# Low weight parts in the raw slots, and one activation at the top of every expert pass

## The chip, the core and the metric

The kernel runs on one core of a Trainium2 chip. Times are device microseconds (us) of one execution. TensorE (PE) multiplies, VectorE (DVE) and ScalarE (ACT) work on elements, GpSimd (POOL) does a small part of a convolution, and SyncE (SP) issues the loads. Of three runs of the kernel before, the median is 1819.68 us (1819.37 to 1820.93).

## The reference

The input is 256 tokens of width 1024. Two residual layers follow, then a final RMSNorm. What matters here is the expert part of the second layer, since it takes 70% of the time:

```python
def moe_swiglu(h, w_router, w_gate, w_up, w_down):
    logits = (t @ w_router).astype(jnp.float32)
    top_vals, top_idx = lax.top_k(logits, TOP_K)          # 2 of 8 experts per token
    gates = jax.nn.softmax(top_vals, axis=-1)
    ...
    for e in range(N_EXPERTS):
        out = out + combine[:, e:e + 1] * swiglu(t, w_gate[e], w_up[e], w_down[e])
# swiglu(h, g, u, d) = (silu(h @ g) * (h @ u)) @ d, with g, u: 1024 x 3584 and d: 3584 x 1024, float32
```

The first layer (two kinds of attention and a dense SwiGLU of width 2816) and the attention and convolution part of the second layer come before it.

## The kernel before

All weights come from memory once, as 399 units of 1 MiB (128 partitions x 2048 floats). Every float32 product is made of three: each weight unit is split into a high part, rounded to the multiplier's format, and a low part, the rest. A unit goes through four hands, in order of its number g:

1. SP loads it into a slot of `raw` (6 slots, `load_half`, line 365). The load of unit g waits for `lo_done` of unit g - 6 (line 367): the slot is free when DVE has read it.
2. ACT copies it into a slot of `whi` (3 slots, `hi`, line 477, the copy is line 483). That waits until PE is done with unit g - 3 (`pe_half`, line 481).
3. DVE writes raw minus high into a slot of `wlo` (3 slots, `lo`, line 777, the subtraction is line 780).
4. PE multiplies with both (lines 1259 to 1261 in the layers, 1617 to 1632 for the experts) and counts `pe_half` up.

An expert pass is 42 units: seven rounds of four (two units of the gate matrix, two of the up matrix), then 14 of the down matrix. Tokens are gathered, so how much PE does depends on how many tokens chose the expert. The kernel has four classes (0 to 3, read from `cls_i` at the top of a pass). In class 0, eight matmuls of 512 columns make a unit (lines 1617 and 1632), in class 1 twelve (line 1620 too), in class 2 twenty. Passes 0, 2, 5, 6 and 7 are of class 0 with the data of this case, pass 1 is of class 1, and passes 3 and 4 are of class 2.

What each engine does in a round is written out unit by unit in program order. In a round of class 0, ACT copies the gate sums of the folded token tile to `e_raw` (line 721), does the high copy of the unit three ahead (line 483), copies the turned product of the round before to `ea_hi` (line 746), does another high copy, and then applies Silu to the folded sums (line 739). PE meanwhile does the up units, and between them the fold of `e_raw` (line 1676). It may start the next round's first unit only when the Silu is done (`e_silu`, waited for at line 1642), since that frees the PSUM bank. The transposes of the product (line 1694) stand behind the second unit of the next round, and line 721 waits for them.

The loads of function tables into ACT (ACT_TABLE_LOAD) are written nowhere: the compiler puts one ahead of an activation wherever, by its reading of the branches, the needed set may not be the one in place. Passes 0 to 6 are a loop with branches on the class, pass 7 is written out behind it.

SP's queue is in the order of the units. Besides weights it holds the small loads of each layer; the load of the router and its gain waits for `od_lo` (line 404), with the units behind it.

Of the kernel before, what the change touches and what calls it, by code (L numbers as in the profile page):

```python
# [27 lines left out]
ACT = mybir.ActivationFunctionType  # L28
# [6 lines left out]
P = 128  # L35
# [3 lines left out]
KD = D // P  # L39
# [21 lines left out]
POOL_BLOCK = 3  # L61
TAP_RING = 8
ACT_TAPS = (1, 4, 9, 15, 21, 27, TAPS)
RAW = 6
RING = 3
HALF = 2048
FFC = D_FF // C
# [51 lines left out]
def trunk(nc, w, out):  # L119

    ctx = ExitStack()
    with ctx:
        def sb(name, shape, dt=F32, at=ctx):
            return at.enter_context(nc.sbuf_tensor(name, shape, dt))
# [2 lines left out]
            return ctx.enter_context(nc.semaphore(name))  # L127


        raw = sb("raw", [P, RAW, HALF])  # L130
        whi = sb("whi", [P, RING, HALF], F32R)
        wlo = sb("wlo", [P, RING, HALF], F32R)
        x = sb("x", [P, T, D])
        kept = sb("kept", [P, K_KEPT])
        gains_row = sb("gains_row", [4 * KD, P])
# [221 lines left out]
        def gm(j, u):  # L357
            return j * JOB + (G_MOE + u)
# [5 lines left out]
        def _(sp_):  # L364
            def load_half(g, s, src, k):
                if not isinstance(g, int) or g >= RAW:
                    sp_.wait_ge(lo_done, g - (RAW - 1))
                    if not isinstance(g, int):
                        sp_.sem_inc(S["load_turn"], 1)
                sp_.dma_start(cols_view(raw[:, s, :], k), src).then_inc(raw_in[s], 16)  # L370
# [79 lines left out]
        def class_of(eng, e):  # L450
            return eng.value_load(cls_i[0:1, bass.ds(e, 1)], min_val=0, max_val=3)
# [16 lines left out]
        def _(act):  # L468
# [5 lines left out]
                ins.then_inc(S["act_chain"], 1)  # L474
                act.wait_ge(S["act_chain"], chain[0])

            def hi(g, s, landed):

                act.wait_ge(raw_in[s], landed)
                if not isinstance(g, int) or g >= RING:  # L480
                    act.wait_ge(pe_half, g - (RING - 1))
                r = (s % RING)
                act.copy(whi[:, r, :], raw[:, s, :]).then_inc(hi_done, 1)  # L483

            def hi_static(g):
                hi(g, g % RAW, 16 * (g // RAW + 1))

            def norm_std(n):

# [209 lines left out]
            def step(j, u, cls, whole, last):  # L699
# [28 lines left out]
                    for h in range(2):  # L728
                        act.copy(y_hi[0][:, h * C:(h + 1) * C], ps[:, Y_BANK[0][h], :]).then_inc(S["y_hi_s"], 1)
                if not last or u + RING < JOB:  # L730
                    hi(gm(j, u + RING), (G_MOE + u + RING) % RAW, 16 * (JOB // RAW) * j + 16 * ((G_MOE + u + RING) // RAW + 1))
                if u < 4 * EC and q == 2:
                    with act.If(whole < 1):
                        with act.If(cls > 1):
# [21 lines left out]
                gathered(0, r)  # L756

            def expert(j, last):
                cls, whole = class_of(act, j), whole_of(act, j)
                for u in range(JOB):  # L760
                    step(j, u, cls, whole, last)
# [6 lines left out]
        def _(dve):  # L768
# [5 lines left out]
                ins.then_inc(S["dve_chain"], 1)  # L774
                dve.wait_ge(S["dve_chain"], chain[0])

            def lo(g, s):
                dve.wait_ge(hi_done, g + 1)
                r = s % RING
                dve.tensor_tensor(wlo[:, r, :], raw[:, s, :], whi[:, r, :].bitcast(F32),  # L780
                                  ALU.subtract).then_inc(lo_done, 1)

            def lo_static(g):
                lo(g, g % RAW)

            def norm_rs(n):

# [347 lines left out]
            def step(j, u, cls, last):  # L1135
# [21 lines left out]
                                                ALU.subtract)  # L1157
                    ins.then_inc(S["y_lo_s"], 1)
                if not last or u + RING < JOB:
                    lo(gm(j, u + RING), (G_MOE + u + RING) % RAW)  # L1160
                if u % 4 == 1 and 4 < u <= 4 * EC + 1:
                    b0 = 0 if c == EC else 4
                    blk = slice(4 * c - 4, 4 * c)
# [92 lines left out]
        def _(pe):  # L1256
# [10 lines left out]
                pe.matmul(dst, a_hi, b_hi, start=start, stop=False)  # L1267
                return pe.matmul(dst, a_hi, b_lo, start=False, stop=stop)

            def half_cols(g, r, a_hi, a_lo, k0, kn, banks, wd, start, stop, rows, packed=False,  # L1270
                          between=None):

                pe.wait_ge(lo_done, g + 1)
                bh, bl = cols_view(whi[:, r, :], kn), cols_view(wlo[:, r, :], kn)
                for t, rs in enumerate(rows):
                    if t and between:
                        between()
                    for k in range(kn):
                        last = product(ps[:, banks[t], 0:wd], a_hi[:, k0 + k, rs], a_lo[:, k0 + k, rs], bh[:, k, :],
                                       bl[:, k, :], start and k == 0, stop and k == kn - 1, packed and t == 1)  # L1280
                last.then_inc(pe_half, 1)

            def half_rows(g, r, a_hi, a_lo, b0, banks, first, final, rows, packed=False):

                pe.wait_ge(lo_done, g + 1)
                bh, bl = cols_view(whi[:, r, :], 2), cols_view(wlo[:, r, :], 2)
# [38 lines left out]
            for g in range(G_IN, G_OUT):  # L1325
                n = g // 2
                if g % 2 == 0 and n >= 2:
                    pe.wait_ge(S["ip_ev"], T * (n - 1))
                half_cols(g, g % RING, e_hi, e_lo, g % 2 * 4, 4, (2 * (n % 2), 2 * (n % 2) + 1), C,
                          g % 2 == 0, g % 2 == 1, BOTH)  # L1330
            pe.wait_ge(S["cr_a"], 1)
            pe.wait_ge(S["cr_b"], 1)
# [109 lines left out]

            def out_half(g0, q, a_hi, a_lo, between=None):

                half_cols(g0 + q, (g0 + q) % RING, a_hi, a_lo, q // 2 * 4, 4, (q % 2 * 2, q % 2 * 2 + 1), C,
                          q < 2, q >= 2, BOTH, between=between)

            pe.wait_ge(S["mx_lo"], T)
# [15 lines left out]
            for g in range(G_FFN, G_DOWN):  # L1464
                q = g - G_FFN
                c = q // 4
                if q < 2:
                    pe.wait_ge(n_lo[1], 2 * (q + 1))
                if q < 4 * FFC:
                    up = q // 2 % 2  # L1470
                    if q % 4 == 0 and c:
                        pe.wait_ge(S["f_silu"], T * c)
                    if q % 4 == 2 and c:
                        pe.wait_ge(S["f_ufree"], T * c)
                    half_cols(g, g % RING, f_hi, f_lo, q % 2 * 4, 4, (2 * up, 2 * up + 1), C, q % 2 == 0, q % 2 == 1,
                              BOTH, between=(lambda: norm_turn(1, (2, 3))) if q == 0 else None)
                    if q % 4 == 1 and c:
                        f_turn(c - 1)
                else:
                    up = q - 4 * FFC  # L1480
                    pe.wait_ge(S["f_ufree" if up else "f_silu"], T * FFC)
                    half_cols(g, g % RING, f_hi, f_lo, 0, KD, (2 * up, 2 * up + 1), D_FF - FFC * C, True, True, BOTH)
                    if not up:
                        f_turn(FFC - 1)
            pe.wait_ge(S["f_silu"], T * (FFC + 1))
            NV = D_FF // 256
            for v in range(NV):
                g = G_DOWN + v
                c = v // 2
                pe.wait_ge(S["f_lo"], T * (c + 1))  # L1490
                half_rows(g, g % RING, fa_hi, fa_lo, 2 * v, ((0, 1), (6, 7)), v == 0, v == NV - 1, BOTH)
                if v == 0:
                    f_turn(FFC)
            norm_turn(2, (0, 1))
            for g in range(G_OIN, G_OOUT):
                q = g - G_OIN
                if q < 2:
                    pe.wait_ge(n_lo[2], 2 * (q + 1))
                n = q // 2
                if q % 2 == 0 and n >= 2:  # L1500
                    pe.wait_ge(S["oi_ev"], T * (n - 1))
                half_cols(g, g % RING, o_hi, o_lo, q % 2 * 4, 4, (2 * (n % 2), 2 * (n % 2) + 1), C, q % 2 == 0, q % 2 == 1,
                          BOTH, between=(lambda: norm_turn(2, (2, 3))) if q == 0 else None)
# [129 lines left out]
                last.then_inc(pe_half, 1)  # L1633

            def unit(j, u, cls):
                g, r = gm(j, u), (G_MOE + u) % RING
                if u < 4 * EC:
                    c, up = u // 4, u // 2 % 2
                    if u == 0:
# [5 lines left out]
                    bh, bl = cols_view(whi[:, r, :], 4), cols_view(wlo[:, r, :], 4)  # L1645

                    def cells(t):
                        rs = slice(t * P, (t + 1) * P)
# [4 lines left out]
                else:  # L1653
# [5 lines left out]
                    bh, bl = cols_view(whi[:, r, :], 2), cols_view(wlo[:, r, :], 2)  # L1659

                    def cells(t):
                        rs = slice(t * P, (t + 1) * P)
# [117 lines left out]
```

## Time and profile before

| | |
|---|---|
| median of 3 runs | 1819.68 us |
| profiled execution, its own time | 1820.81 us |
| its span | 1819.0 us |
| busy, share of the span | PE 90%, PEld (weight loads) 71%, ACT 69%, DVE 65%, POOL 2% |
| mean granted TensorE clock | 0.937 |
| weight subtraction, line 780 (DVE) | 399 times, 2.29 us |
| high copy, line 483 (ACT) | 399 times, 1.91 us |
| table loads put ahead of line 483 | 112 times, 1.28 us |
| weight load of 1 MiB, issue to landing | 4.8 to 5.5 us for most |
| memory traffic | 425.85 MB, 234 GB/s over the span |

A busy share is an average over parts with different limits. The expert passes run from 525.8 to 1801 us, and the views by stretch below tell them apart. "PEclk" is the TensorE clock that was granted, 1.0 being 2.4 GHz and 0.5 being 1.2 GHz. In a waits line the name left of the arrow waited for the one right of it.

### The profile page before, as it was taken

Reading aid. Unit: us, or ns where it says so; the run is one execution under the profiler, and the core shown is the slowest. Engines: PE = TensorE matmul, PEld = TensorE weight load, DVE = VectorE, ACT = ScalarE, POOL = GpSimd, SP = SyncE. Lnnn points to the kernel's source line nnn. Section 1 sums busy time; section 2 is a strip of 40 time slices with the busy share of each in tenths; the row PEclk is TensorE's granted clock in tenths of the full one; section 3 lists DMA queues with packets and bytes.
Section 4 is the critical chain, followed back from the end, with each engine's and each line's share of the span. In section 5 each row is a group of like instructions: output and inputs, shape, how many; then the busy total and the mean of one; then the engine's idle time right before and its main releaser. Section 6 shows DMA issues by size and latency. Waiting matters only on the chain.

```text
span 1819.0 us, 21669 instructions
## 1 busy us (share of the span) xinstructions
PE 1639.4 (90%) x7183; PEld 1295.9 (71%) x7184; DVE 1183.0 (65%) x971; ACT 1262.3 (69%) x1126; POOL 29.1 (2%) x35
## 2 busy tenths in 40 slices
PE   8989999997987799997799999999999779778777
PEld 6758888775766587776588788888887657556655
DVE  4644545469777688877685554555546678778667
ACT  5454443356468889878886774577646888987985
POOL 0000000005000000000000000000000000000000
PEclk9969999999888899998899999999999889889888
DMA  8502655460348799997896556656566879879884
GB/s 327 189 18 70 208 180 170 160 210 24 108 160 285 287 377 320 332 320 275 283 371 205 189 199 214 195 181 211 205 207 219 289 288 382 299 285 370 279 289 185
DMA packets 184409, 425.85 MB, mean 234 GB/s; under 512 B 8196, under 2 KB 11444, under 8 KB 184278
## 3 DMA queue, kind: packets, MB, share of 16 engines
q1 hardware_dynamic: 184278, 423.86, 66.6%
q8 instruction: 112, 1.84, 0.4%
q14 instruction: 19, 0.16, 0.0%
HBM read 422.77 MB, written 1.06 MB: 233 GB/s over the span
## 4 chain that ended last, share of the span: by engine, by line
PE 71%; ACT 11%; issue 11%; DVE 5%; ACTq 1%; DVEq 1%; DMA 0%; SPq 0%
PE ps L1617 14%; PE ps L1632 14%; PE ps L1261 6%; PE ps L1259 6%; PE ps L1260 6%; PE ps L1620 6%; PE ps L1629 4%; PE ps L1623 4%; ACT L483 3%; ACT whi L483 3%; PE ps L1694 2%; ACT L739 2%; DVE wlo L780 2%; PE ps L1301 1%; DVE cv L1013 1%
## 5 line engine op out<-in xcount | busy, mean ns | idle before, releaser
L780 DVE TENSOR_TENSOR wlo<-raw,whi 128x2048 fp32r<-128x2048 f32 x399 | 911.0, 2293 | 529.4 <-ACT whi L483 525.5
L483 ACT CAST whi<-raw 128x2048 fp32r<-128x2048 f32 x399 | 759.3, 1908 | 352.8 <-PE ps L1632 181.9
L1617 PE MATMUL ps<-whi,g_hi 128*128 128x512 f32 x896 | 304.6, 466 | 88.9 <-ACT e_a L739 85.2
L1617 PEld LDWEIGHTS ps<-whi,g_hi 128*128 128x128 f32 x896 | 182.0, 211 | 161.1 <-issue 102.0
L1632 PE MATMUL ps<-wlo,g_hi 128*128 128x512 f32 x896 | 268.1, 424 | 6.6 <-issue 5.8
L1632 PEld LDWEIGHTS ps<-wlo,g_hi 128*128 128x128 f32 x896 | 185.8, 208 | 56.6 <-issue 6.5
L1617 PE MATMUL ps<-whi,ea_hi 128*128 128x512 f32 x448 | 129.4, 412 | 21.0 <-ACT e_a L739 17.8
L483 ACT ACT_TABLE_LOAD x112 | 143.7, 1283 | 2.0
L1632 PE MATMUL ps<-wlo,ea_hi 128*128 128x512 f32 x448 | 127.5, 407 | 0.5
L1617 PEld LDWEIGHTS ps<-whi,ea_hi 128*128 128x128 f32 x448 | 82.8, 197 | 38.3 <-issue 16.0
L1632 PEld LDWEIGHTS ps<-wlo,ea_hi 128*128 128x128 f32 x448 | 87.0, 196 | 25.1 <-DVE wlo L780 4.2
L1620 PE MATMUL ps<-whi,g_lo 128*128 128x512 f32 x336 | 92.1, 395 | 0.0
L1620 PEld LDWEIGHTS ps<-whi,g_lo 128*128 128x128 f32 x336 | 63.1, 188 | 15.3
L1261 PE MATMUL ps<-whi,f_lo 128*128 128x512 f32 (+1 forms) x192 | 72.8, 379 | 0.0
L1259 PE MATMUL ps<-whi,f_hi 128*128 128x512 f32 (+1 forms) x192 | 72.3, 376 | 0.0
L1260 PE MATMUL ps<-wlo,f_hi 128*128 128x512 f32 (+1 forms) x192 | 72.1, 375 | 0.0
L1623 PE MATMUL ps<-whi,g_hi 128*128 128x512 f32 x224 | 61.3, 395 | 0.0
L1629 PE MATMUL ps<-wlo,g_hi 128*128 128x512 f32 x224 | 61.3, 395 | 0.0
L1676 PE MATMUL ps<-e_raw,kept 128*128 128x512 f32 x98 | 52.0, 613 | 8.8 <-DVE x L1200 8.8
L1694 PEld LDWEIGHTS ps<-kept,e_a 128*128 128x128 f32 x392 | 50.2, 191 | 3.1
L1694 PE MATMUL ps<-kept,e_a 128*128 128x128 f32 x392 | 51.6, 275 | 0.0
L1259 PE MATMUL ps<-whi,e_hi 128*128 128x512 f32 x128 | 51.2, 400 | 0.0
(306 smaller groups left out, 2187.5 us busy)
## 6 DMA issues: line engine op xcount, KB each, us to landing
raw<-in_od_exp_gate_dram SPq DMA_DIRECT2D x112, 1024.0 KB, 5.5
raw<-in_od_exp_up_dram SPq DMA_DIRECT2D x112, 1024.0 KB, 5.5
raw<-in_od_exp_down_dram SPq DMA_DIRECT2D x112, 1024.0 KB, 5.0
raw<-in_ev_w_in_dram SPq DMA_DIRECT2D x12, 1024.0 KB, 11.2
raw<-in_ev_ffn_gate_dram SPq DMA_DIRECT2D x11, 1024.0 KB, 5.0
raw<-in_ev_ffn_up_dram SPq DMA_DIRECT2D x11, 1024.0 KB, 5.1
raw<-in_ev_ffn_down_dram SPq DMA_DIRECT2D x11, 1024.0 KB, 4.8
raw<-in_od_w_in_dram SPq DMA_DIRECT2D x10, 1024.0 KB, 5.1
```

Source lines behind the costliest of these rows:

```text
L483: act.copy(whi[:, r, :], raw[:, s, :]).then_inc(hi_done, 1)
L780: dve.tensor_tensor(wlo[:, r, :], raw[:, s, :], whi[:, r, :].bitcast(F32), ALU.subtract).then_inc(lo_done, 1)
L1259: pe.matmul(dst, a_hi, b_hi, start=start, stop=False)
L1260: pe.matmul(dst, a_hi, b_lo, start=False, stop=False)
L1261: return pe.matmul(dst, a_lo, b_hi, start=False, stop=stop)
L1617: pe.matmul(dst, a_hi, b_hi, start=first, stop=False)
L1620: pe.matmul(dst, a_lo, b_hi, start=False, stop=False)
L1623: pe.matmul(dst, a_hi, b_hi, start=first, stop=False)
L1629: pe.matmul(dst, a_hi, b_lo, start=False, stop=final)
L1632: last = pe.matmul(dst, a_hi, b_lo, start=False, stop=final)
L1676: pe.matmul(ps[:, 6, :], kept[:, K_FOLD:K_FOLD + P], e_raw[:], start=True, stop=True).then_inc(S["e_tr"], 1)
L1694: last = pe.matmul(ps[:, (0 if c == EC - 1 else 4) + t, i * P:(i + 1) * P], e_a[:, t, i * P:(i + 1) * P], kept[:, K_FOLD:K_FOLD + P], star ...
```

## The change

It has two parts. First, `wlo` no longer has slots of its own: it lies on the same bytes as `raw`, now 7 slots, and DVE writes the low part over the raw data that it reads. PE reads it there, so the load of unit g waits until PE is done with unit g - 7 (`pe_half`) and no longer for DVE. `whi` keeps 3 slots. Together 10 slots of 8 KB per partition take the place of 12. Second, ACT runs one Silu of a 128x1 value at the top of `expert`, and writes it to a cell that nobody reads before the final norm sets it.

```diff
-RAW = 6
+RAW = 7
...
-        raw = sb("raw", [P, RAW, HALF])
+        with ExitStack() as loads:
+            raw = sb("raw", [P, RAW, HALF], F32, loads)
+        wlo = sb("wlo", [P, RAW, HALF], F32R)
         whi = sb("whi", [P, RING, HALF], F32R)
-        wlo = sb("wlo", [P, RING, HALF], F32R)
...
                 if not isinstance(g, int) or g >= RAW:
-                    sp_.wait_ge(lo_done, g - (RAW - 1))
+                    sp_.wait_ge(pe_half, g - (RAW - 1))
...
             def expert(j, last):
+                act.activation(std[:, NORMS, 0:1], eps[:], ACT.Silu)
                 cls, whole = class_of(act, j), whole_of(act, j)
...
-            def lo(g, s):
+            def lo(g, s, r):
                 dve.wait_ge(hi_done, g + 1)
-                r = s % RING
-                dve.tensor_tensor(wlo[:, r, :], raw[:, s, :], whi[:, r, :].bitcast(F32),
+                dve.tensor_tensor(wlo[:, s, :], raw[:, s, :], whi[:, r, :].bitcast(F32),
                                   ALU.subtract).then_inc(lo_done, 1)
...
-                bh, bl = cols_view(whi[:, r, :], kn), cols_view(wlo[:, r, :], kn)
+                bh, bl = cols_view(whi[:, r, :], kn), cols_view(wlo[:, s, :], kn)
```

The remaining lines of the diff hand the two slot numbers, of the high part (r) and of the raw and low one (s), to the functions that need them.

ACT's instructions in a round of the expert loop, from the copy of the gate sums on; before, with the branches of all classes in a row:

```order
L721 COPY e_raw<-ps 128x512
L719 UNCONDITIONAL_BRANCH
L481 REGISTER_ALU
L483 ACT_TABLE_LOAD
L483 CAST whi<-raw 128x2048
L742 COMPARE_AND_BRANCH
L743 REGISTER_ALU
```

and the same place now:

```order
L721 COPY e_raw<-ps 128x512
L719 UNCONDITIONAL_BRANCH
L482 REGISTER_ALU
L483 CAST whi<-raw 128x2048
L743 COMPARE_AND_BRANCH
L744 REGISTER_ALU
```

The table load ahead of the high copy is gone. A few instructions on, at the Silu of the same round (line 739 before, 740 now), it read:

```order
L738 REGISTER_ALU
L739 ACT_TABLE_LOAD
L739 ACTIVATE e_a<-ps 128x512
L737 UNCONDITIONAL_BRANCH
L481 REGISTER_ALU
L483 ACT_TABLE_LOAD
L483 CAST whi<-raw 128x2048
```

and now:

```order
L739 REGISTER_ALU
L740 ACTIVATE e_a<-ps 128x512
L738 UNCONDITIONAL_BRANCH
L482 REGISTER_ALU
L483 CAST whi<-raw 128x2048
```

Both table loads there are gone too, the one ahead of the Silu and the one behind it. In the whole program of ACT, 100 table loads stood before and 17 stand now; the expert loop has none left, and one stands ahead of it, at the first new activation. On the other engines no compute instruction moves.

SP's queue where the experts' loads begin, before:

```order
L370 DMA raw<-in_od_exp_gate_dram 128x4x512 [waits lo_done]
L405 DMA gain_row<-in_od_norm_ffn_dram 128x1024 [waits od_lo]
L406 DMA router<-in_od_router_dram 128x8x8
L370 DMA raw<-in_od_exp_gate_dram 128x4x512 [waits lo_done]
L370 DMA raw<-in_od_exp_up_dram 128x4x512 [waits lo_done] x2
L370 DMA raw<-in_od_exp_gate_dram 128x4x512 [waits lo_done] x2
```

and now:

```order
L371 DMA raw<-in_od_exp_gate_dram 128x4x512 [waits pe_half]
L406 DMA gain_row<-in_od_norm_ffn_dram 128x1024 [waits od_lo]
L407 DMA router<-in_od_router_dram 128x8x8
L371 DMA raw<-in_od_exp_gate_dram 128x4x512 [waits pe_half]
L371 DMA raw<-in_od_exp_up_dram 128x4x512 [waits pe_half] x2
L371 DMA raw<-in_od_exp_gate_dram 128x4x512 [waits pe_half] x2
L371 DMA raw<-in_od_exp_up_dram 128x4x512 [waits pe_half]
```

One more unit stands ahead of the loop, and every load waits for PE in place of DVE.

## Rows read from the trace of the kernel before

**Rows 1.** Stretches of the class 0 passes: start:end, length, busy us, PEclk, DMA share, GB/s

```profile
525.77:663.91 138.14, 115.53 (x479) 90.57 (x479) 101.36 (x65) 120.68 (x94) 0.00 (x0) 0.89 0.80 286
...
sum 693.24, PE 572.46 PEld 443.80 DVE 522.19 ACT 605.66 POOL 0.00; mean PE 114.49 PEld 88.76 DVE 104.44 ACT 121.13 POOL 0.00
```

**Rows 2.** The same view: pass 1, pass 3, pass 2's rounds and its down part

```profile
663.91:803.09 139.18, 135.12 (x605) 106.92 (x605) 108.03 (x69) 118.21 (x87) 0.00 (x0) 0.99 0.93 329
941.95:1163.60 221.65, 221.65 (x1010) 179.07 (x1011) 118.33 (x83) 138.75 (x116) 0.00 (x0) 1.00 0.63 213
803.09:907.04 103.95, 81.21 (x311) 61.66 (x310) 75.07 (x53) 90.84 (x72) 0.00 (x0) 0.87 0.82 285
907.04:941.95 34.91, 34.30 (x168) 28.61 (x169) 31.08 (x17) 32.39 (x26) 0.00 (x0) 0.96 0.97 368
```

**Rows 3.** Waits of PE: who waited for whom, us in total, times, longest

```profile
PE ps L1617 <- ACT e_a L739: 103.0, 31, 3.9
```

**Rows 4.** Timeline of PE in pass 2: start, length, instructions [idle before <-releaser]

```profile
832.02 2.07 PE L1617 MATMUL ps<-whi,g_hi 128*128 128x512 f32 x4 [2.72 <-ACT e_a L739]
...
837.21 1.05 PE L1694 MATMUL ps<-kept,e_a 128*128 128x128 f32 x8
...
839.04 1.09 PE L1632 MATMUL ps<-wlo,g_hi 128*128 128x512 f32 x4
839.97 1.02 PE L1676 MATMUL ps<-e_raw,kept 128*128 128x512 f32 x2
...
846.42 2.07 PE L1617 MATMUL ps<-whi,g_hi 128*128 128x512 f32 x4 [3.57 <-ACT e_a L739]
...
852.81 1.05 PE L1694 MATMUL ps<-kept,e_a 128*128 128x128 f32 x8
```

**Rows 5.** Timeline of ACT in the same round

```profile
838.30 0.59 ACT L721 COPY e_raw<-ps 128x512 f32<-128x512 f32 x1 [0.38 <-PE ps L1694]
...
840.20 1.90 ACT L483 CAST whi<-raw 128x2048 fp32r<-128x2048 f32 x1
842.01 0.58 ACT L746 CAST ea_hi<-ps 128x512 fp32r<-128x512 f32 x1
842.49 1.90 ACT L483 CAST whi<-raw 128x2048 fp32r<-128x2048 f32 x1
844.40 1.28 ACT L739 ACT_TABLE_LOAD   x1
845.70 0.60 ACT L739 ACTIVATE e_a<-ps 128x512 f32<-128x512 f32 x1
```

**Rows 6.** Granted clock in two stretches, one behind a long wait, one behind a short one

```profile
846.00:849.00 3.00, 2.58 (x6) 2.10 (x7) 1.56 (x2) 2.97 (x3) 0.00 (x0) 0.50 0.95 348
1538.00:1540.00 2.00, 2.00 (x9) 1.40 (x8) 2.00 (x4) 1.97 (x3) 0.00 (x0) 1.00 1.06 388
```

**Rows 7.** Timeline of PE: the short wait, and the start of pass 1's down part

```profile
1537.56 1.12 PE L1676 MATMUL ps<-e_raw,kept 128*128 128x512 f32 x2 [1.37 <-DVE x L1200]
...
756.17 1.80 PE L1617 MATMUL ps<-whi,ea_hi 128*128 128x512 f32 x4 [3.16 <-DVE ea_lo L1171]
```

**Rows 8.** Timeline of ACT in pass 1: the Silu of two rounds in a row

```profile
711.85 0.60 ACT L718 ACTIVATE e_a<-ps 128x512 f32<-128x512 f32 x1
...
724.30 0.60 ACT L718 ACTIVATE e_a<-ps 128x512 f32<-128x512 f32 x1
```

**Rows 9.** A stretch in which loads are always under way (columns as in rows 1)

```profile
635.00:680.00 45.00, 44.25 (x215) 36.55 (x214) 38.73 (x24) 39.73 (x32) 0.00 (x0) 1.00 1.02 378
```

**Rows 10.** DMA issues of the page: size of each, median us from issue to landing

```profile
raw<-in_od_exp_gate_dram SPq DMA_DIRECT2D x112, 1024.0 KB, 5.5
```

**Rows 11.** The page's group of low subtractions: count, busy us, mean ns, idle before

```profile
L780 DVE TENSOR_TENSOR wlo<-raw,whi 128x2048 fp32r<-128x2048 f32 x399 | 911.0, 2293 | 529.4 <-ACT whi L483 525.5
```

**Rows 12.** Two multiplications or subtractions of DVE: ns min/median/max

```profile
L1171 DVE TENSOR_TENSOR ea_lo<-ps,ea_hi x21: 678/681/684, 692.5 to 1326.9; 128x512 fp32r<-128x512 f32 x21
...
L1145 DVE TENSOR_TENSOR e_a<-ps,e_a x56: 680/684/693, 540.7 to 1770.5; 128x512 f32<-128x512 f32 x56
```

More of the change, by code:

```diff
@@ L475, in link, with hi @@
                 act.wait_ge(S["act_chain"], chain[0])
-            def hi(g, s, landed):
+            def hi(g, s, r, landed):
                 act.wait_ge(raw_in[s], landed)
@@ L481, in hi @@
                     act.wait_ge(pe_half, g - (RING - 1))
-                r = (s % RING)
                 act.copy(whi[:, r, :], raw[:, s, :]).then_inc(hi_done, 1)
             def hi_static(g):
-                hi(g, g % RAW, 16 * (g // RAW + 1))
+                hi(g, g % RAW, g % RING, 16 * (g // RAW + 1))
             def norm_std(n):
@@ L730, in step @@
                 if not last or u + RING < JOB:
-                    hi(gm(j, u + RING), (G_MOE + u + RING) % RAW, 16 * (JOB // RAW) * j + 16 * ((G_MOE + u + RING) // RAW + 1))
+                    hi(gm(j, u + RING), (G_MOE + u + RING) % RAW, (G_MOE + u) % RING,
+                       16 * (JOB // RAW) * j + 16 * ((G_MOE + u + RING) // RAW + 1))
                 if u < 4 * EC and q == 2:
@@ L775, in link @@
                 dve.wait_ge(S["dve_chain"], chain[0])
-            def lo(g, s):
+            def lo(g, s, r):
                 dve.wait_ge(hi_done, g + 1)
-                r = s % RING
-                dve.tensor_tensor(wlo[:, r, :], raw[:, s, :], whi[:, r, :].bitcast(F32),
+                dve.tensor_tensor(wlo[:, s, :], raw[:, s, :], whi[:, r, :].bitcast(F32),
                                   ALU.subtract).then_inc(lo_done, 1)
             def lo_static(g):
-                lo(g, g % RAW)
+                lo(g, g % RAW, g % RING)
             def norm_rs(n):
@@ L1159, in step @@
                 if not last or u + RING < JOB:
-                    lo(gm(j, u + RING), (G_MOE + u + RING) % RAW)
+                    lo(gm(j, u + RING), (G_MOE + u + RING) % RAW, (G_MOE + u) % RING)
                 if u % 4 == 1 and 4 < u <= 4 * EC + 1:
@@ L1268, in product, with half_cols @@
                 return pe.matmul(dst, a_hi, b_lo, start=False, stop=stop)
-            def half_cols(g, r, a_hi, a_lo, k0, kn, banks, wd, start, stop, rows, packed=False,
+            def half_cols(g, r, s, a_hi, a_lo, k0, kn, banks, wd, start, stop, rows, packed=False,
                           between=None):
                 pe.wait_ge(lo_done, g + 1)
-                bh, bl = cols_view(whi[:, r, :], kn), cols_view(wlo[:, r, :], kn)
+                bh, bl = cols_view(whi[:, r, :], kn), cols_view(wlo[:, s, :], kn)
                 for t, rs in enumerate(rows):
@@ L1281, in half_cols, with half_rows @@
                 last.then_inc(pe_half, 1)
-            def half_rows(g, r, a_hi, a_lo, b0, banks, first, final, rows, packed=False):
+            def half_rows(g, r, s, a_hi, a_lo, b0, banks, first, final, rows, packed=False):
                 pe.wait_ge(lo_done, g + 1)
-                bh, bl = cols_view(whi[:, r, :], 2), cols_view(wlo[:, r, :], 2)
+                bh, bl = cols_view(whi[:, r, :], 2), cols_view(wlo[:, s, :], 2)
                 for t, rs in enumerate(rows):
@@ L1328, in _ @@
                     pe.wait_ge(S["ip_ev"], T * (n - 1))
-                half_cols(g, g % RING, e_hi, e_lo, g % 2 * 4, 4, (2 * (n % 2), 2 * (n % 2) + 1), C,
+                half_cols(g, g % RING, g % RAW, e_hi, e_lo, g % 2 * 4, 4, (2 * (n % 2), 2 * (n % 2) + 1), C,
                           g % 2 == 0, g % 2 == 1, BOTH)
@@ L1443, in out_half @@
             def out_half(g0, q, a_hi, a_lo, between=None):
-                half_cols(g0 + q, (g0 + q) % RING, a_hi, a_lo, q // 2 * 4, 4, (q % 2 * 2, q % 2 * 2 + 1), C,
+                half_cols(g0 + q, (g0 + q) % RING, (g0 + q) % RAW, a_hi, a_lo, q // 2 * 4, 4, (q % 2 * 2, q % 2 * 2 + 1), C,
                           q < 2, q >= 2, BOTH, between=between)
@@ L1474, in _ @@
                         pe.wait_ge(S["f_ufree"], T * c)
-                    half_cols(g, g % RING, f_hi, f_lo, q % 2 * 4, 4, (2 * up, 2 * up + 1), C, q % 2 == 0, q % 2 == 1,
+                    half_cols(g, g % RING, g % RAW, f_hi, f_lo, q % 2 * 4, 4, (2 * up, 2 * up + 1), C, q % 2 == 0, q % 2 == 1,
                               BOTH, between=(lambda: norm_turn(1, (2, 3))) if q == 0 else None)
@@ L1481, in _ @@
                     pe.wait_ge(S["f_ufree" if up else "f_silu"], T * FFC)
-                    half_cols(g, g % RING, f_hi, f_lo, 0, KD, (2 * up, 2 * up + 1), D_FF - FFC * C, True, True, BOTH)
+                    half_cols(g, g % RING, g % RAW, f_hi, f_lo, 0, KD, (2 * up, 2 * up + 1), D_FF - FFC * C, True, True, BOTH)
                     if not up:
@@ L1490, in _ @@
                 pe.wait_ge(S["f_lo"], T * (c + 1))
-                half_rows(g, g % RING, fa_hi, fa_lo, 2 * v, ((0, 1), (6, 7)), v == 0, v == NV - 1, BOTH)
+                half_rows(g, g % RING, g % RAW, fa_hi, fa_lo, 2 * v, ((0, 1), (6, 7)), v == 0, v == NV - 1, BOTH)
                 if v == 0:
@@ L1501, in _ @@
                     pe.wait_ge(S["oi_ev"], T * (n - 1))
-                half_cols(g, g % RING, o_hi, o_lo, q % 2 * 4, 4, (2 * (n % 2), 2 * (n % 2) + 1), C, q % 2 == 0, q % 2 == 1,
+                half_cols(g, g % RING, g % RAW, o_hi, o_lo, q % 2 * 4, 4, (2 * (n % 2), 2 * (n % 2) + 1), C, q % 2 == 0, q % 2 == 1,
                           BOTH, between=(lambda: norm_turn(2, (2, 3))) if q == 0 else None)
@@ L1635, in unit @@
             def unit(j, u, cls):
-                g, r = gm(j, u), (G_MOE + u) % RING
+                g, r, s = gm(j, u), (G_MOE + u) % RING, (G_MOE + u) % RAW
                 if u < 4 * EC:
@@ L1644, in unit @@
                         pe.wait_ge(S["e_ufree"], EC * j + c)
-                    bh, bl = cols_view(whi[:, r, :], 4), cols_view(wlo[:, r, :], 4)
+                    bh, bl = cols_view(whi[:, r, :], 4), cols_view(wlo[:, s, :], 4)
                     def cells(t):
@@ L1658, in unit @@
                     pe.wait_ge(S["e_lo"], EC * j + (max(v // 2 + 1, EC - 1) if v == 0 else v // 2 + 1))
-                    bh, bl = cols_view(whi[:, r, :], 2), cols_view(wlo[:, r, :], 2)
+                    bh, bl = cols_view(whi[:, r, :], 2), cols_view(wlo[:, s, :], 2)
                     def cells(t):
```

## The prediction, made before the changed kernel had run

> **What bounds the kernel now.** I read the stretches by expert pass first, then the waits of PE, then one round on PE and on ACT side by side, and last the stretches of the DMA.
>
> The five class 0 passes take 693.2 us together, 138.65 each, and PE is busy for 114.5 of them at a clock of about 0.89 [rows 1]. Pass 1 takes 139.2 us at 135.1 busy; pass 3 is PE from end to end, 221.65 of 221.65 us [rows 2], and pass 4 is like it. So the classes differ: in class 0 something else than PE sets the time. The waits name it: 31 times PE's first unit of a round waited for ACT's Silu, 103.0 us in all [rows 3]. In the round shown, ACT starts the copy of the gate sums at 838.30 and PE resumes at 846.42, after 3.57 us of idleness [rows 4, 5]. ACT does not idle in between: two high copies, two small ones, and two table loads of 1.28 us (one ahead of 840.20, one at 844.40). So the chain of a round is: PE's first two units and the transposes, then ACT's queue up to the Silu, then PE again.
>
> The wait costs twice. Behind it the granted clock is 0.50, the lower of the two levels, 1.2 GHz [rows 6], and PE needs 6.39 us (846.42 to 852.81) for the two units of the new round [rows 4]. At full clock four matmuls take 0.93 us (839.04 to 839.97, rows 4), so two units take 3.72.
>
> The DMA is the next limit. In the 45 us in which loads were always under way it moved 378 GB/s at a share of 1.02 [rows 9]: 2.77 us for 1 MiB, and 116.5 us for the 42 units of a pass. The rounds of pass 2 use it at 0.82, the down part at 0.97 and 368 GB/s [rows 2].
>
> **The activation at the top.** The compiler then knows the table set at every branch, and the order shows no table load left in the passes: 17 in the program in place of 100. A class 0 round had three. Two lie in the chain: copy to high copy is 1.90 us from start to start, high copy to Silu 3.21 [rows 5]. Without a table load a short copy is followed by a high copy after 0.48 (842.01 to 842.49), and a high copy by the next thing after 1.81 (840.20 to 842.01). So 1.42 and 1.40 go, 2.8 us a round. PE's wait of 3.57 shrinks to 0.75. The third, behind the Silu, is beside PE's next unit; it goes too and is worth nothing by itself.
>
> A table load costs ACT 1.28 us here plus 0.01 to 0.02 on either side [rows 5]. The Trainium skill (ScalarE: Activation LUTs, What ACT_TABLE_LOAD costs) adds about 1.38 us of drain to the load, 2.66 us for each switch. By that the chain would lose 5.3 us a round, more than PE's whole wait; the trace shows no such drain, and I go by its rows.
>
> Does the clock come back? Behind an idle time of 1.37 us [rows 7] it stayed 1.00 [rows 6]; 0.75 is shorter. With a full clock the round is 3.72 (two units) + 1.09 (transposes to ACT's copy, 837.21 to 838.30) + 8.12 - 2.8 (copy to PE's restart) = 10.1 us. PE's wait at the second round of pass 2 falls away as well.
>
> Pass 2 step by step. PE's first wait there is for DVE, late by one table load ahead of its high copy: an estimate of 1.0 for it and 2.0 for the slow clock behind it, from the speeds above. The second round's wait, 2.7 (832.02, rows 4). The other five take 15.0 each (832.02 to 907.04, rows 4 and 2) and go to 10.1: 24.5. The down part starts slow, 2.6 (two slow units less two fast ones) of its 34.9. Sum 32.8, so 138.9 goes to 106.1 by the engines alone. DVE has per round four subtractions at about 2.21 and 1.1 of small work, 9.9, just under 10.1, so there is nothing to spare below that.
>
> But 42 units at 106.1 are 2.53 us each, and memory gives one in 2.77. Over a pass the engines outrun it by 42 x 0.24 = 10 us. A pass that starts with all slots full (passes 0, 2 and 5, behind slow consumers) has four loads in advance, 4 x 2.53 - 5.5 of landing [rows 10] = 4.6 us, and ends at 111.5; passes 6 and 7 get the 116.5 of the DMA. Mean 113.5: the lower bound. If the clock stays at its lower level behind every wait, only the table loads go: 1.0 + 2.7 + 5 x 2.8 = 17.7, 121 us a pass: the upper bound of this case. The middle is 117.3; I take 118, since two queues that limit in turn lose a little at each handover. Five passes give 5 x 20.65 = 103 us.
>
> Pass 1: a round takes 12.45 us from Silu to Silu [rows 8], and ACT never idles in it (three table loads, 3.85 us). PE needs 48 matmuls at 0.233, 11.2, and 0.4 of transposes: 11.6. Five such rounds give 4.3. At the down part PE waited 3.16 for a product whose high copy stood late in ACT's queue [rows 7]; most of it and some slow clock behind it go: 3.7. Together 8. Passes 3 and 4: nothing, PE has no idle time. The stretch ahead of 525.77 us: its table loads stay, nothing.
>
> The eight new activations are 128x1; the nearest row, 0.60 for 128x512 [rows 5], bounds them at 4.8 us in all. They run beside PE's first units, behind which three high copies are ready: taken as 0.
>
> **The low part over the raw data.** DVE's subtraction keeps its shape. Does writing over its own operand slow it? L1145 writes over what it reads in 684 ns, L1171 elsewhere in 681 [rows 12]; they read one operand from PSUM, so that is near evidence, not proof. Taken as 0; bounds: 0 below, since nothing gets shorter, and the full 2.29 of a second pass above [rows 11], priced with the rivals.
>
> The load of unit g is now released when PE ends g - 7, and its high copy can start when PE ends g - 3: four units of PE's time to land. At 2.53 us that is 10.1 against 5.5 [rows 10]. Before, it was released by the subtraction of g - 6, which is done some 4 us behind PE's end of g - 9, with high copy possible six units later: 15.2 - 4 = 11.2. So the reserve in a running pass hardly shrinks, by about 1 us. Behind SP's waiting load stand only later loads. What does shrink is the store after a pause: 7 units in place of 9. Where PE takes over 2.77 a unit afterwards that is free; at pass 0 it may cost 2 x 2.77 = 5.5 once, and at least 0. I take 0, since there the four loads in advance are still ahead of PE, and keep 5.5 for the range.
>
> **Sum.** 103 + 8 = 111 us off the profiled execution: 1820.8 - 111 = 1709.8 (its span is 1.8 less). That execution lies 1.1 above the median of the runs, so 1708.5.
>
> **Rivals.**
> (B) The DMA does not get to its peak. PE now gives slots back in bursts, and a PE that waits gives none. For it: pass 1, loaded throughout, reached a share of 0.93 and 329 GB/s over its length. Against it: 368 in the down parts, whose bursts are just as uneven [rows 2]. At 329 the 44.0 MB of a pass take 134 us, at 368 120; the middle, 127, saves 5 x 11.8, and half of pass 1's 8: 63 us, 1756.5.
> The Trainium skill (HBM Reference, Specifications) gives about 358 GB/s as a core's share and about 425 for a core that streams alone. By the first a pass takes 123.0 us and the case lies between mine and B; by the second, 103.6, the DMA would bind nowhere. The trace has 378 [rows 9].
> (C) No change: the table loads go, but a round keeps its length because something else ends at the same time. For it: DVE waited 525.5 us for high copies in all [rows 11], so many things ride on one chain. Against it: ACT has no idle time between copy and Silu [rows 5]. 1819.
> (D) Slower: the subtraction over its own operand. DVE is busy 104.4 of 138.65 us in a class 0 pass [rows 1], so up to 34.2 / 42 = 0.8 us more per subtraction could hide at the old pace. From there, at over 3.1 us each, the kernel is slower than before. At twice 2.29, a class 0 pass takes 104.4 + 96.2 = 200.6, pass 1 204, passes 3 and 4 stay under PE's 221.65: 5 x 62 + 65 = 375 more, about 2195. Against it: rows 12.
>
> **How the numbers follow.** My case 0.71, from 1686 (113.5 a pass) to 1724 (121 a pass); B 0.21; C 0.04; D 0.04. The range takes my case nearly whole and B's near half: 1690 to 1756. A measurement here can tell about 0.2% (3.6 us) from no change. Faster: 0.71 + 0.21 = 0.92; same 0.04; slower 0.04.
>
> **What would show it.** ACT: 17 table loads executed, none of them in the passes, where 112 stood ahead of line 483 alone. PE's first unit of a round waits about 0.75 us for the Silu in place of 3.57, or for a high copy that itself waited for a DMA. The class 0 passes last 113 to 121 us at 360 to 380 GB/s, PEclk over 0.95 in their rounds. Passes 3 and 4 keep 221.65. Line 780 keeps 2.29 us; a longer one speaks for D. Idle times of ACT that end with a raw load at a DMA share well under 0.95 speak for B. I am wrong if class 0 passes stay above 124 us, or if the stretch ahead of 525.77 gets longer by more than 2 us.

## The result, and the profile after it

The changed kernel takes 1685.2 us (median of 4 runs, 1684.38 to 1687.94) against 1819.53 us of the kernel before on the same chip: 0.9263 of it, 95% interval 0.9247 to 0.9279. It is 134 us faster. The prediction had the sign and the mechanism, but 111 us, and its range ended at 1690, above the result.

The profiled execution has a span of 1686.1 us (1819.0 before). Here are the class 0 passes and, below the dots, passes 1 and 3 and the down part of pass 2, in the view by stretches (columns as in rows 1: start:end, length, busy us of PE, weight loads, DVE, ACT, POOL, granted clock, DMA share, GB/s):

```profile
525.77:634.51 108.74, 103.24 (x478) 81.08 (x479) 99.23 (x64) 91.05 (x73) 0.00 (x0) 1.00 0.99 371
765.82:878.88 113.06, 103.56 (x479) 80.88 (x478) 105.25 (x68) 95.84 (x76) 0.00 (x0) 1.00 1.01 380
1323.61:1438.96 115.35, 105.17 (x480) 81.69 (x478) 104.86 (x69) 96.81 (x78) 0.00 (x0) 0.98 0.98 365
1438.96:1551.31 112.35, 106.09 (x478) 83.47 (x479) 105.45 (x69) 95.46 (x77) 0.00 (x0) 0.97 1.04 390
1551.31:1670.10 118.79, 103.58 (x431) 77.40 (x430) 102.38 (x62) 87.37 (x66) 0.00 (x0) 0.96 0.94 347
sum 568.29, PE 521.64 PEld 404.52 DVE 517.18 ACT 466.53 POOL 0.00; mean PE 104.33 PEld 80.90 DVE 103.44 ACT 93.31 POOL 0.00
...
634.51:765.82 131.31, 131.26 (x604) 107.10 (x605) 109.52 (x70) 94.05 (x70) 0.00 (x0) 1.00 0.99 353
878.88:1102.05 223.17, 223.17 (x1010) 180.32 (x1011) 119.19 (x84) 104.39 (x91) 0.00 (x0) 0.99 0.63 207
842.38:878.88 36.50, 33.72 (x168) 27.32 (x169) 32.15 (x16) 30.53 (x23) 0.00 (x0) 1.00 1.03 402
```

The five class 0 passes went from 693.24 us [rows 1] to 568.29: 125.0 us, 113.7 a pass. Pass 1 went from 139.18 [rows 2] to 131.31: 7.9. Pass 3 is 1.5 us longer, pass 4 as before (221.56 both times), the stretch ahead of 525.77 is unchanged to 0.01 us, and the end behind pass 7 is 1.6 us shorter (16.0 for 17.6). The sum is the whole difference of the spans, 132.9 us.

DVE's work in the class 0 passes has hardly changed (103.44 us a pass, 104.44 before), but it is now 91% of the pass, and PE's fell from 114.49 to 104.33: the same matmuls at a clock of 0.96 to 1.00. A round of pass 2, on PE and on ACT (start, length, instructions [idle before <-releaser]):

```profile
810.99 1.20 PE L1618 MATMUL ps<-whi,g_hi 128*128 128x512 f32 x4 [0.76 <-ACT e_a L740]
812.02 1.10 PE L1633 MATMUL ps<-wlo,g_hi 128*128 128x512 f32 x4
812.96 1.10 PE L1618 MATMUL ps<-whi,g_hi 128*128 128x512 f32 x4
813.90 1.09 PE L1633 MATMUL ps<-wlo,g_hi 128*128 128x512 f32 x4
814.83 1.05 PE L1695 MATMUL ps<-kept,e_a 128*128 128x128 f32 x8
...
815.92 0.59 ACT L721 COPY e_raw<-ps 128x512 f32<-128x512 f32 x1 [0.79 <-PE ps L1695]
816.40 1.91 ACT L483 CAST whi<-raw 128x2048 fp32r<-128x2048 f32 x1
818.21 0.58 ACT L747 CAST ea_hi<-ps 128x512 fp32r<-128x512 f32 x1
818.69 1.92 ACT L483 CAST whi<-raw 128x2048 fp32r<-128x2048 f32 x1
820.50 0.60 ACT L740 ACTIVATE e_a<-ps 128x512 f32<-128x512 f32 x1
821.29 1.91 ACT L483 CAST whi<-raw 128x2048 fp32r<-128x2048 f32 x1 [0.19 <-DMA raw<-in_od_exp_up_dram]
```

From copy to high copy is 0.48 us where it was 1.90, from high copy to Silu 1.81 where it was 3.21 [rows 5]. PE's wait is 0.76 for 3.57, and its first two units take 3.84 us (810.99 to 814.83) for 6.39 [rows 4]. The last line shows something new: a high copy that waited for a load to land. The waits of PE, next to rows 3, and then two groups of the instructions that tell of table loads and of the low subtraction:

```profile
PE ps L1618 <- ACT e_a L740: 22.6, 25, 2.2
PE ps L1633 <- DVE wlo L781: 6.7, 8, 3.0
...
L760 ACT ACT_TABLE_LOAD x7 | 9.0, 1283 | 0.1
...
L781 DVE TENSOR_TENSOR wlo<-raw,whi 128x2048 fp32r<-128x2048 f32 x399 | 909.9, 2291 | 385.9 <-ACT whi L483 382.7
```

The table load that stands once in the program, at the new activation, lies inside the loop, not ahead of it: it is executed at the top of seven passes. The 112 loads ahead of line 483 are gone, and 23 table loads are executed in all, where 198 were. Writing the low part over its operand takes 2291 ns; elsewhere it took 2293 [rows 11].

### The profile page after: what moved, and what is told of

Read it like the earlier page. It is cut to its first block, busy times and chain, and to the rows that moved or that the text cites. A ratio compares the mean times of both kernels' runs of the same rounds, so it can differ in the third digit from the quotient of the medians.

```text
span 1686.1 us, 21503 instructions
## 1 busy us (share of the span) xinstructions
PE 1586.0 (94%) x7183; PEld 1258.7 (75%) x7184; DVE 1180.9 (70%) x971; ACT 1029.8 (61%) x959; POOL 29.4 (2%) x35
## 4 chain that ended last, share of the span: by engine, by line
PE 76%; ACT 7%; issue 7%; DMA 5%; DVE 4%; ACTq 1%; DVEq 1%; SPq 0%
PE ps L1618 14%; PE ps L1633 14%; PE ps L1621 7%; PE ps L1262 6%; PE ps L1260 6%; PE ps L1261 6%; PE ps L1624 5%; PE ps L1630 5%; DMA raw<-in_od_exp_down_dram 4%; ACT whi L483 4%; PE ps L1695 2%; PE ps L1302 1%; DVE wlo L781 1%; PE ps L1677 1%; DVE cv L1014 1%
## 5 line engine op out<-in xcount | busy, mean ns | idle before, releaser
L781 DVE TENSOR_TENSOR wlo<-raw,whi 128x2048 fp32r<-128x2048 f32 x399 | 909.9, 2291 | 385.9 <-ACT whi L483 382.7
L1618 PE MATMUL ps<-whi,g_hi 128*128 128x512 f32 x896 | 276.4, 431 | 21.9 <-ACT e_a L740 16.5
L1633 PE MATMUL ps<-wlo,g_hi 128*128 128x512 f32 x896 | 248.4, 399 | 7.9 <-issue 4.8
L1618 PEld LDWEIGHTS ps<-whi,g_hi 128*128 128x128 f32 x896 | 164.8, 191 | 86.0 <-issue 31.2
L1633 PEld LDWEIGHTS ps<-wlo,g_hi 128*128 128x128 f32 x896 | 170.2, 190 | 50.2 <-issue 5.0
L1618 PE MATMUL ps<-whi,ea_hi 128*128 128x512 f32 x448 | 124.8, 400 | 6.7 <-ACT e_a L740 6.1
L1633 PEld LDWEIGHTS ps<-wlo,ea_hi 128*128 128x128 f32 x448 | 83.6, 189 | 29.4 <-DVE wlo L781 10.3
L1624 PE MATMUL ps<-whi,g_hi 128*128 128x512 f32 x224 | 61.5, 396 | 0.0
L1630 PE MATMUL ps<-wlo,g_hi 128*128 128x512 f32 x224 | 61.4, 396 | 0.0
L1262 PE MATMUL ps<-whi,e_lo 128*128 128x512 f32 x128 | 51.1, 399 | 0.0
```

The costliest lines, as they stand in the source:

```text
L781: dve.tensor_tensor(wlo[:, s, :], raw[:, s, :], whi[:, r, :].bitcast(F32), ALU.subtract).then_inc(lo_done, 1)
L1262: return pe.matmul(dst, a_lo, b_hi, start=False, stop=stop)
L1618: pe.matmul(dst, a_hi, b_hi, start=first, stop=False)
L1624: pe.matmul(dst, a_hi, b_hi, start=first, stop=False)
L1630: pe.matmul(dst, a_hi, b_lo, start=False, stop=final)
L1633: last = pe.matmul(dst, a_hi, b_lo, start=False, stop=final)
```

## The experiments

**Which part of the change does it.** The activation alone, in the kernel before:

```diff
             def expert(j, last):
+                act.activation(std[:, NORMS, 0:1], eps[:], ACT.Silu)
```

> The kernel before with only the activation at the top of every expert pass; 6 raw and 3 low slots stay apart. Theory A (the whole gain is the table loads that leave the chain, and the clock that comes back with the shorter wait): 1685 us give or take 4, class 0 passes at 113.7 us, PE's wait for the Silu 0.75 us. Theory B (the 7 shared slots supply part of it, since more loads are under way at once): class 0 passes at 116.5 us or more, 1699 us or more, and a DMA rate near the 378 GB/s of before.

Measured: 1681.35 us (1678.63 to 1682.40), ratio 0.9242, interval 0.9212 to 0.9271. Its first three class 0 passes, and the sum of all five, in the view by stretches:

```profile
524.89:634.84 109.95, 104.58 (x478) 82.22 (x479) 99.83 (x64) 91.79 (x73) 0.00 (x0) 0.98 0.93 348
766.13:879.91 113.78, 105.06 (x479) 81.65 (x478) 105.24 (x68) 95.57 (x76) 0.00 (x0) 0.99 1.00 370
1324.66:1436.74 112.08, 104.58 (x479) 81.88 (x478) 103.39 (x69) 95.16 (x78) 0.00 (x0) 0.98 0.97 359
...
sum 564.07, PE 521.30 PEld 403.27 DVE 516.96 ACT 466.79 POOL 0.00; mean PE 104.26 PEld 80.65 DVE 103.39 ACT 93.36 POOL 0.00
```

The lines read like those of the changed kernel, and the five class 0 passes take 564.07 us together. Theory A holds, theory B falls: the one line brings the whole gain. The other part alone:

```diff
-                act.activation(std[:, NORMS, 0:1], eps[:], ACT.Silu)
```

> The changed kernel without the activation at the top: shared slots alone, the table loads back (three a round). Theory A: 1820 us give or take 4, the rounds at 15.0 us, the low subtraction at 2.29 us. Theory B: 1820 us too, or up to 10 us less, since the DMA was already limiting in the down parts and would run nearer its peak. If writing over the operand costs anything, line 780's subtraction shows it here.

Measured: 1821.2 us, ratio 1.0011, interval 0.9996 to 1.0027. Shared slots by themselves change nothing; the subtraction took 2291 ns in this run as well.

**How deep the slots must be.** The changed kernel with `RAW = 6`.

> The changed kernel with 6 shared slots in place of 7, activation kept: only three units of PE's time for a load to land. Theory A (depth is not what matters as long as a load lands in time): three units at 2.53 us are 7.6 us against 5.5 to 9 us of landing, so loads come late in class 0 passes: 1690 to 1710 us. Theory B (depth sets the DMA's rate): over 1710 us, the rate in the passes below 360 GB/s.

Measured: 1701.44 us, ratio 0.9356 (0.9327 to 0.9384). Inside theory A's span. Two of its class 0 passes:

```profile
769.08:886.02 116.94, 106.50 (x480) 82.94 (x478) 105.49 (x68) 96.00 (x76) 0.00 (x0) 0.97 1.00 374
1447.95:1563.63 115.68, 105.04 (x479) 82.15 (x479) 105.26 (x69) 95.28 (x77) 0.00 (x0) 0.99 1.02 378
```

Each is 3 to 4 us longer than with seven, with the DMA still loaded at a share of 1.00 or more. In a shared scheme the seventh slot is worth 16 us here; without it a load gets three units of PE's time to land.

**Engines or memory.** The kernel before with the activation, and half the bytes in each expert load:

```diff
+                kk = k // 2 if half else k
-                sp_.dma_start(cols_view(raw[:, s, :], k), src)
+                sp_.dma_start(cols_view(raw[:, s, :], k)[:, 0:kk, :], src[:, 0:kk, :])
```

> The kernel before with the activation at the top, and every load from the seventh unit of the experts on brings half of its rows (the rest of the slot keeps older weights): the engines' work is whole, the memory traffic of the passes is halved. Working of the forecast: a class 0 pass by the engines alone takes 106.1 us, so the five save another 5 x 7.6 = 38 us: 1647 us. If passes stay at 113 us, the DMA does not limit them; something on the engines does.

Measured: 1668.29 us (one run; this kernel leaves out half of the experts' weights). Its class 0 passes together and pass 2's two parts:

```profile
sum 549.09, PE 514.63 PEld 401.21 DVE 516.21 ACT 467.70 POOL 0.00; mean PE 102.93 PEld 80.24 DVE 103.24 ACT 93.54 POOL 0.00
...
764.53:841.98 77.45, 71.46 (x311) 54.55 (x310) 72.75 (x53) 64.97 (x54) 0.00 (x0) 0.98 0.65 190
841.98:875.64 33.66, 32.92 (x168) 27.56 (x169) 32.33 (x17) 31.14 (x25) 0.00 (x0) 1.00 0.71 212
```

The forecast of 1647 us was missed by 21. With the memory at a share of 0.65 a pass still takes 549.09 / 5 = 109.8 us, and no high copy waits for a load. So the engines alone need 109.8, not the 106.1 of the prediction. The kernel to compare with is the one with the activation alone, which has the same slots: there a pass takes 564.07 / 5 = 112.8, so the full loads add 3.0, not the 7.4 between 106.1 and 113.5. A DMA share of 1.00 reads like a hard limit, but halving the bytes gains only 13 us in all (1681.35 to 1668.29). Two limits lie close together, and the busy share of one of them does not tell which it is.

**What sets the peak of the memory.** The changed kernel with gate and up units read from the down matrix, whose rows are 4 KB in one piece:

```diff
             if u < 4 * EC:
+                b0 = 2 * (u % (2 * EC))
+                return ED[:, one, b0:b0 + 2, :].rearrange("p e b n -> p (e b) n"), 2
```

> The changed kernel with the gate and up units of the experts loaded from the down matrix (the wrong weights, the same number of bytes): every row of a load is 4 KB in one piece in place of 2 KB. Theory (the size of a piece sets the peak: 387 GB/s in the rounds, 408 in the down parts of the changed kernel): the rate in the rounds goes to 405 GB/s where loads are always under way, and passes 6 and 7 get 2 to 4 us shorter each; 1676 to 1681 us. Rival (the difference is what the engines do beside the loads): no change, 1685 us, 387 GB/s in the rounds.

Measured: 1676.99 us (one run; it multiplies by the wrong weights). In the rounds of pass 6, first of this kernel, then of the changed one in the same place:

```profile
1475.00:1500.00 25.00, 22.73 (x99) 16.87 (x98) 24.34 (x16) 22.29 (x19) 0.00 (x0) 1.00 1.03 408
```

```profile
1475.00:1500.00 25.00, 23.49 (x110) 18.22 (x109) 24.78 (x16) 20.98 (x18) 0.00 (x0) 1.00 1.05 386
```

The theory holds: at pieces of 2 KB the loads move 386 GB/s, at 4 KB 408, with the same engines at work. This run also reads each row of the down matrix three times over; that this is not the cause is likely, since the down parts of the changed kernel, which read each row once, moved 402 (842.38 to 878.88 above). A pass's 28 units at 2.72 us and 14 at 2.57 need 112.1 us, not the 116.5 of the prediction. Its 378 GB/s [rows 9] lie below both rates, so that stretch, though loads were always under way in it, was not at its peak throughout.

**What the clock has to do with it.** One, two and three copies of a constant, 128x512, on ACT ahead of the Silu of each class 0 round:

```diff
                             act.wait_ge(S["e_tr"], 2 * EC * j + (2 * c + 1))
+                            act.copy(scrap[:, 0, :], kept[:, 0:C])
                             act.activation(e_a[:, 0, :], ps[:, 6, :], ACT.Silu).then_inc(S["e_silu"], 1)
```

> The changed kernel with one copy of a 128x512 constant on ACT ahead of the Silu in every class 0 round (about 0.5 us more in the chain). PE's wait for the Silu grows from 0.75 to 1.2 us. Theory: the clock stays at 1.00, as behind the 1.37 us of the rows before the prediction; 35 rounds at 0.5 give at most 17 us, less where the DMA limits: 1690 to 1702 us. Rival (the clock falls behind any wait over 0.75): 1740 us.

Measured: 1686.17 us (one run, 1 us from the changed kernel, and 4 below the least that the theory allowed).

> The same with two copies (about 1.0 us more). PE's wait 1.75 us. Theory: no row of before shows a wait between 1.4 and 2.2 us; either the clock holds (35 x 1.0 less what the DMA hides: 1700 to 1720 us) or it falls to 1.2 GHz behind each wait, which adds 2.6 us a round: up to 1800 us.

Measured: 1727.19 us, between the two cases.

> The same with three copies (about 1.5 us more). PE's wait 2.2 us. Theory (the lower clock is the second half of what the table loads cost): the clock falls behind the wait, rounds go from 10.2 to between 13.5 and 14.3 us, and the kernel takes over 1780 us, though ACT's added work is only 35 x 1.5 = 52 us. Rival (the table loads cost their own length and no more): at most 1685 + 52 = 1737 us.

Measured: 1754.54 us. That is less than the 1780 that the theory named, and more than the 1737 of its rival. PE's first unit of a round, and the granted clock behind it, with one, two and three copies (with one, also the down part of pass 2):

```profile
825.65 1.19 PE L1620 MATMUL ps<-whi,g_hi 128*128 128x512 f32 x4 [1.25 <-ACT e_a L742]
...
826.00:829.00 3.00, 3.00 (x14) 2.43 (x13) 3.00 (x3) 2.49 (x2) 0.00 (x0) 1.00 1.05 388
...
847.15:880.68 33.53, 32.92 (x168) 27.53 (x169) 31.59 (x16) 30.08 (x23) 0.00 (x0) 1.00 1.03 399
```

```profile
825.43 1.20 PE L1621 MATMUL ps<-whi,g_hi 128*128 128x512 f32 x4 [1.80 <-ACT e_a L743]
...
838.25 1.20 PE L1621 MATMUL ps<-whi,g_hi 128*128 128x512 f32 x4 [1.76 <-ACT e_a L743]
...
849.52 1.30 PE L1621 MATMUL ps<-whi,g_hi 128*128 128x512 f32 x4 [1.77 <-ACT e_a L743]
...
826.00:829.00 3.00, 3.00 (x10) 2.31 (x9) 2.80 (x3) 1.78 (x2) 0.00 (x0) 0.60 1.00 365
```

```profile
823.74 2.07 PE L1622 MATMUL ps<-whi,g_hi 128*128 128x512 f32 x4 [2.29 <-ACT e_a L744]
...
824.00:827.00 3.00, 3.00 (x8) 2.33 (x9) 2.45 (x3) 1.40 (x1) 0.00 (x0) 0.51 1.05 386
```

A wait of 1.25 us in every round leaves the clock alone, and the kernel is no longer for it. The rounds are longer (10.75 us for 10.24), but the down part of pass 2 is shorter, 33.53 us for 36.50, about what it is with half the loads (33.66): while the rounds go slower, the loads catch up. Half a microsecond further the kernel is 41 us longer. Behind waits of nearly the same length the clock now falls in some rounds and holds in others: from 825.43 to 838.25 a round takes 12.82 us, from 838.25 to 849.52 only 11.27. In the four class 0 passes of the loop it fell in 9 of the 16 rounds behind a wait of about 1.8 us, and with three copies, behind 2.3, in 13 of 16, where a round takes 13.3 us, not the 13.5 to 14.3 of the theory. Both keep the kernel below the 1780 us of the theory. A fall costs 1.5 us (12.82 less 11.27, rounded). Of the 41 us at most 18 are the second copy's own length, which nothing hides any more (an estimate: 35 rounds at 0.52 us); most of the rest goes with the clock. So the same 0.5 us was worth 0 or 41 us by where the wait stands. The table loads had pushed it to 3.57, beyond both.

**A better version?** The Silu ahead of the second high copy, so that the last 0.75 us of wait goes. In both kernels the step of ACT reads now:

```diff
+                if u < 4 * EC and q == 2:
+                    with act.If(whole < 1):
+                        ...
                 if not last or u + RING < JOB:
                     hi(gm(j, u + RING), ...)
-                if u < 4 * EC and q == 2:
-                    with act.If(whole < 1):
-                        ...
```

All four kernels below ran on one chip.

> The kernel before with the activation, and the Silu of a class 0 round (and of the folded tile in class 2) put ahead of the second high copy in ACT's queue. PE's wait of 0.75 us a round goes. Theory A (PE's wait for the Silu still sets the round): 30 rounds at 0.75, 22 us less, 1659 us. Theory B (with the wait gone the DMA sets passes 6 and 7 at 111.9 us, and DVE, at 9.9 us a round, the others): 0 to 10 us less, 1671 to 1681 us.

> The same order of ACT in the changed kernel with its 7 shared slots. Theory A: 1663 us. Theory B: 1675 to 1685 us.

> The kernel before with only the activation, 6 raw and 3 low slots apart, on the same chip. 1681 us give or take 3, as in its first run.

> The changed kernel once more, on the same chip as the three runs beside it. 1685 us give or take 3. If the shared slots cost something (a slot is held until PE is done, the prefetch behind a pause is two units shorter), it lies 2 to 5 us above the kernel with the activation alone; if they cost nothing, within 2 us of it.

| kernel | median us | ratio to the kernel before | 95% interval |
|---|---|---|---|
| activation alone (6 + 3 slots apart) | 1680.83 | 0.9230 | 0.9209 to 0.9251 |
| with the Silu first | 1682.79 | 0.9246 | 0.9227 to 0.9266 |
| changed kernel (7 shared slots) | 1684.24 | 0.9258 | 0.9237 to 0.9280 |
| with the Silu first | 1688.84 | 0.9268 | 0.9246 to 0.9291 |

Theory A falls in both. Theory B is right that other limits take over, but nothing at all is gained: both medians lie above its spans (1682.79 against 1671 to 1681, 1688.84 against 1675 to 1685). PE no longer waits for the Silu. It waits for low parts instead, 38 times where the activation alone had 5 such waits:

```profile
PE ps L1633 <- DVE wlo L781: 15.6, 38, 2.3
```

The activation alone came out 3.4 us below the changed kernel here and 3.9 in its first run, on another chip; the intervals overlap, so that the shared slots cost 3 to 4 us is likely and not shown. What would cost it was not singled out. The fastest kernel measured is the one with one line added to the kernel before, and what the shared slots bring is 16 KB per partition.

## Why the prediction missed

**What held.** The chain of a round was read rightly: 2.8 us a round leave it, the wait is 0.75 (forecast 0.75), the clock comes back (1.00 in passes 0 and 2, 0.96 to 0.98 in the other three), a round takes 10.24 us from one restart of PE to the next, 810.99 to 821.23 (forecast 10.1). Pass 1 gave 7.9 (8), the stretch ahead of the experts 0 (0), the subtraction over its operand 0 (0), the reserve of a running pass was enough with four units. The smaller store at pass 0 cost nothing: it is the shortest class 0 pass, 108.7 us, and takes 109.95 with the slots apart. Rival D fell with the 2291 ns and with the slots alone; rival C with the result; rival B with 365 to 390 GB/s in four of the five class 0 passes, where it put 329 to 368; pass 7, with stalls of its own, had 347.

**The step that failed** is "I take 118" for a class 0 pass, where 113.7 was measured: 5 x 4.3 = 22 of the 23 us missed. Its root is the middle that was taken, and the lower bound beside it was right by luck.

The term is the middle between a pass at full clock (113.5) and one whose clock stays low (121). That gave half the weight to a case that the rows spoke against: behind a wait of 1.37 us the clock had stayed up [rows 6, 7], and 0.75 is well below. A question that the rows decide is no place for a middle. The delays show how wide the margin was: 1.25 us is still harmless, and at about 1.8 the clock falls in half of the rounds.

The lower bound, 113.5, is near the 113.7 measured, but by two errors that cancel. The engines' own time was 106.1 in the working and is 109.8 with half the loads. In pass 2's rounds it is 77.5 where 73.8 stood. PE's first wait, for DVE's sums, was to shrink by one table load, and the slow clock behind it to go. Neither went: the wait was 2.19 us before and is 2.29 with half the loads, and two matmuls behind it took 1.70 us. That makes 3.0 us, and five rounds at 0.14 more make 0.7. The wait stayed because the one table load that is left stands in the same chain, ahead of a high copy that DVE then waits for. First PE before and with half the loads, then ACT and DVE in the changed kernel:

```profile
814.72 2.07 PE L1676 MATMUL ps<-e_raw,kept 128*128 128x512 f32 x2 [2.19 <-DVE x L1200]
...
776.26 1.70 PE L1678 MATMUL ps<-e_raw,kept 128*128 128x512 f32 x2 [2.29 <-DVE x L1202]
...
768.92 1.28 ACT L760 ACT_TABLE_LOAD   x1
770.21 0.20 ACT L760 ACTIVATE std<-eps 128x1 f32<-128x1 f32 x1
770.32 1.90 ACT L483 CAST whi<-raw 128x2048 fp32r<-128x2048 f32 x1
...
772.25 4.58 DVE L781 TENSOR_TENSOR wlo<-raw,whi 128x2048 fp32r<-128x2048 f32 x2 [1.03 <-ACT whi L483]
```

In the down part the engines' time is 33.7 for 32.3; DVE is busy there for 32.33 of 33.66 us. The DMA's time was 116.5 and is 112. Its rate had been taken from a stretch of before that did not reach the peak.

The further 0.7 us "for handovers" was a guess with nothing behind it. And the range had its lower end 4 us above my own best case, 1686; it had been left out as unlikely, and it came.

**Smaller steps.** "17 table loads, none of them in the passes" was wrong: 17 stand in the program, but 23 are executed, seven of them at the top of a pass. The one of pass 2 costs about 1.0 us of DVE's time, as shown above; what the kernel would gain without them was not tested. "Passes 3 and 4: nothing" holds for pass 4; pass 3 lost 1.5 us, since the clock fell at its start, behind two waits shortly one after the other (that both were needed for it is not shown). Its first eight matmuls took 3.4 us, which at full clock are 1.9:

```profile
876.38 1.20 PE L1633 MATMUL ps<-wlo,ea_hi 128*128 128x512 f32 x4 [1.13 <-DVE wlo L781]
878.88 1.89 PE L1618 MATMUL ps<-whi,g_hi 128*128 128x512 f32 x4 [1.30 <-issue]
```

The page of the Trainium skill that puts a drain of some 1.38 us on top of each table load (ScalarE: Activation LUTs, What ACT_TABLE_LOAD costs) does not fit this chain: each of the two loads took 1.40 to 1.42 us with it when it went, not 2.66, and PE's wait fell by 2.8, not to nothing. Its 1283 ns for the load itself agree to the nanosecond.
The share of 358 GB/s per core that the Trainium skill gives (HBM Reference, Specifications (TRN2)) would have made a class 0 pass 123.0 us; this core, which streamed alone, had 386 to 408. The page's figure for a core alone, about 425, lies above both; the fastest 5 us of the changed kernel's passes moved 413.

## What to carry to other kernels

Look for table loads that stand in a chain that another engine waits for, and price them by that engine's clock as well as by their own length: here 2.8 us a round bought 4.8. One activation at the top of a loop body, of the set that its branches need, can remove all but one a turn of the loop; look which chain that one stands in. When an engine's wait goes, bound what is next by each limit alone, and test with a run that takes one of them away; a DMA share of 1.00 did not mean that memory was what the kernel waited for.

## What the runs showed of the hardware

- PE's granted clock stayed at 1.00 (2.4 GHz) behind waits of 0.75 and 1.25 us once a round of some 10 us. It was 0.60 in the 3 us behind one of 1.80, and 0.51 behind one of 2.29, but not behind every such wait: it fell in 9 of 16 rounds at about 1.8 us and in 13 of 16 at 2.3. So the length of one wait is not the whole rule. In the changed kernel the wait of 2.28 us at the first fold of pass 2 is followed by matmuls at full speed, and with half the loads the wait of 2.29 us in the same place by slow ones (776.26 above):

```profile
777.55 1.13 PE L1677 MATMUL ps<-e_raw,kept 128*128 128x512 f32 x2 [2.28 <-DVE x L1201]
```

- Loads of 1 MiB, one behind another, moved 408 GB/s in pieces of 4 KB and 386 in pieces of 2 KB.
- The median time from issue to landing of the gate loads rose from 5.5 us to 8.1 when the passes got faster.
- Pass 7, which is written out behind the loop, has stalls of its own. PE stood still there for 4.77 us in the kernel before and in the changed one, and for 2.55 with half the loads. With the memory at a share of 0.94, DVE once stood still for 3.9 us in pass 7 of the changed kernel, though nothing that the profile shows held it (the row below), and pass 7 is its slowest class 0 pass, 118.8 us. The cause of these stalls stays open.

```profile
1606.79 0.42 DVE L1176 TENSOR_TENSOR ea_hi<-ps,ea_hi 128x256 fp32r<-128x256 f32 x1 [3.89 <-issue]
```
